# Who casts the first weights, who writes them back, and when the DMA casts and the taps run

### Which function is being tuned?

```python
def reference(x, mem, ...):          # x (16, 2048, 1024) f32, mem (16, 256, 1024)
    mem_k, mem_v = split(rmsnorm(mem, mem_norm_g) @ w_mem_kv)
    for i in range(2):
        h = rmsnorm(x, norm_pre_g[i])
        if i == 0:   # retention: q, k (8 heads of 128, rotated), v (8 of 192), memory queries, gate
            branch, xq, gate = retention_branch(h @ ret_w_in, positions)   # 1024 x 6144
        else:        # u * sigmoid(g), causal depthwise convolution of 31 taps, layernorm, silu
            branch, xq, gate = conv_branch(h @ conv_w_in, ...)             # 1024 x 5632
        xa = memory_attention(xq, mem_k, mem_v)                            # 4 heads of 128
        y = concatenate([branch, xa]) * silu(gate)
        x = x + rmsnorm(y @ w_out[i], norm_post_g[i])                      # 2048 x 1024
    return x
```

### What does the change do?

VectorE keeps the casts of block 0 alone, ScalarE those of blocks 1, 2, 3, 7 and the two memory blocks; GpSimd takes those of blocks 4, 5, 6, 8, 9, 10 and 11, six of them after the rotations and the last within the first chunk. ScalarE writes its own pieces back on its own queue, right after each cast. The DMA casts of `ret_w_out` move from after the rotations to after the last of GpSimd's casts; those of the first `conv_w_in` units from the chunks of the first stage to its end, and each later group takes one unit from its neighbour. Nine of the twelve products of taps move from the rotations to chunks 1 to 3, the last three into the next stage, so `dws` and `eye32` get memory of their own. The loads of the memory rows and constants come after the loads of the first twelve pieces, and `mem_keys` comes before the angles of the next group.

```diff
-        by_vector = [i for i in range(n_first) if blocks[i // 4] in
-                     [("in0", 0, b) for b in (0, 5, 6, 8, 9, 10, 11)]]
+        by_vector = range(4)
+        by_pool = range(n_first - 28, n_first)
...
+        dws = sb("dws", [128, 12 * 32], F32)
+        eye32 = sb("eye32", [128, 32], F32)
...
     # VectorE, layer0
+                    if first:
+                        mem_keys(s)
                     if g + 1 < ng:
                         rope_angles(g + 1)
                     if first:
-                        mem_keys(s)
                         if g == 0:
-                            cast_block(("in0", 0, 5))
...
-                    if g == 0:
-                        cast_block(("in0", 0, 6))
...
     # ScalarE, cast_block
+                        a.wait_ge(s_wca, N.at("wca", n))
+                        a.dma_start(out=w_home(w)[:, 2 * (n % 4):2 * (n % 4) + 2, :], in_=WS[:, n % NWS]
+                                    ).then_inc(s_wsv[n % NWS], 16)
...
-                    if g == 0:
-                        cast_block(("in0", 0, 4))
...
     # GpSimd, layer0
-                        if g == 0:
-                            taps(3 * blk, 3 * blk + 3)
...
                     if g == 0:
-                        casts(0, 2)
+                        for b in (4, 5, 6, 8, 9, 10):
+                            cast_block(("in0", 0, b))
                     if g == min(1, ng - 1):
-                        casts(6, 12)
+                        casts(5, 11)
+                        taps(9, 12)
                     for c in range(NCH):
...
-                        if g == 0:
-                            casts(2 + c, 3 + c)
+                        if g == 0 and c == 0:
+                            cast_block(("in0", 0, 11))
+                            casts(0, 2)
+                        elif g == 0:
+                            taps(3 * c - 3, 3 * c)
...
                     if g == min(1, ng - 1):
-                        casts(12, 15)
+                        casts(11, 15)
+                    if g == 0:
+                        casts(2, 5)
...
+                def cast_block(w):
+
+                    for n in range(4 * bnum[w], 4 * bnum[w] + 4):
+                        p.wait_ge(s_wst[n % 4], 16 * (n // 4 + 1))
+                        p.wait_ge(*w_used(n - NWS))
+                        p.wait_ge(s_wsv[n % NWS], 16 * (n // NWS))
+                        p.tensor_copy(out=WS[:, n % NWS].rearrange("p a b -> p (a b)"), in_=X[1][:, n % 4, :]
+                                      ).then_inc(s_wcp, 1)
+                        N.up("wcp", n)
...
     # SyncE
-                        if 4 <= i < n_first + 4:
+                        if 4 <= i < n_first + 4 and (i - 4 in by_vector or i - 4 in by_pool):
                             w_save(i - 4)
...
+                w_until(("in0", 0, 0))
                 mem_load(0)
...
-                w_until(("in0", 0, 0))
```

More of the change, by code:

```diff
@@ L183, in emit @@
         otmp = a32(37 * KB, D)
-        dws = a32(54 * KB, 12 * 32)
-        eye32 = a32(54 * KB + 1536, 32)
         WO_AT = [[(0, 4, 46), (4, 8, 0), (12, 6, 8), (18, 9, 16), (27, 2, 28), (29, 2, 32), (31, 1, 36)],
@@ L270, in emit @@
         s_wcv = sem("w_cast_vector")
+        s_wcp = sem("w_cast_gpsimd")
         s_wsv = [sem(f"w_saved{i}") for i in range(NWS)]
@@ L329, in wk, with w_home @@
             return WS[:, piece(w, k), k % 2, :]
+        def w_home(w):
+            kind, _, b = w
+            return {"kv": wkv_s, "in0": win_s[0], "in1": win_s[1]}[kind][b]
         def cast_done(n):
-            return (s_wcv, N.at("wcv", n)) if n in by_vector else (s_wca, N.at("wca", n))
+            if n in by_vector:
+                return s_wcv, N.at("wcv", n)
+            return (s_wcp, N.at("wcp", n)) if n in by_pool else (s_wca, N.at("wca", n))
         def w_in(w, k):
@@ L815, in cast_block @@
                         v.wait_ge(s_wst[n % 4], 16 * (n // 4 + 1))
-                        if n >= NWS:
-                            v.wait_ge(*w_used(n - NWS))
-                            v.wait_ge(s_wsv[n % NWS], 16 * (n // NWS))
                         v.tensor_copy(out=WS[:, n % NWS].rearrange("p a b -> p (a b)"), in_=X[1][:, n % 4, :]
@@ L1032, in layer0 @@
                     prob_in(0, g, 0)
-                    if g == 0:
-                        cast_block(("in0", 0, 8))
                     maximum(0, g, 2)
@@ L1038, in layer0 @@
                     maximum(0, g, 3)
-                    if g == 0:
-                        cast_block(("in0", 0, 9))
                     normalise(0, g, 2)
@@ L1044, in layer0 @@
                     prob_in(0, g, 3)
-                    if g == 0:
-                        cast_block(("in0", 0, 10))
                     head(g, 0)
@@ L1063, in layer0 @@
                         minus_mean(g, c, 1)
-                        if g == 0 and c == 0:
-                            cast_block(("in0", 0, 11))
                     tail(g, 1)
@@ L1426, in pool_program @@
                 p.dma_start(out=ones[:], in_=cd["c_ones"]).then_inc(s_ident, 16)
-                p.dma_start(out=eye32, in_=cd["c_eye32"]).then_inc(s_taps, 16)
-                p.dma_start(out=dws, in_=dw_d).then_inc(s_taps, 16)
+                p.dma_start(out=eye32[:], in_=cd["c_eye32"]).then_inc(s_taps, 16)
+                p.dma_start(out=dws[:], in_=dw_d).then_inc(s_taps, 16)
                 p.memset(mhalf[:], -0.5).then_inc(s_fill, 1)
@@ L1510, in taps @@
                                         in0=dws[:, 32 * cb:32 * cb + 32].unsqueeze(2).broadcast_to([128, 32, 32]),
-                                        in1=eye32.unsqueeze(1).broadcast_to([128, 32, 32]), op=ALU.mult
+                                        in1=eye32[:].unsqueeze(1).broadcast_to([128, 32, 32]), op=ALU.mult
                                         ).then_inc(s_fill, 1)
@@ L1529, in sync_program @@
                 issued = [0]
-                def w_home(w):
-                    kind, _, b = w
-                    return {"kv": wkv_s, "in0": win_s[0], "in1": win_s[1]}[kind][b]
                 def w_stage(i):
```

### What does the profiler show before the change?

The page is one execution under the profiler, slowest core; times in us unless marked ns, Lnnn a source line. Parts: engine busy times, 40 slices in busy tenths (PEclk is TensorE's granted clock), DMA queues, the critical chain, the costliest instruction groups (busy, mean ns, idle before and its releaser), DMA issues.

```text
span 2624.1 us, 47115 instructions; the slowest of 8 cores (2587.3 to 2624.1 us)
## 1 busy us (share of the span) xinstructions
PE 2296.4 (88%) x14656; PEld 1106.6 (42%) x14656; DVE 1263.0 (48%) x2967; ACT 1211.6 (46%) x2445; POOL 329.1 (13%) x323
## 2 busy tenths in 40 slices
PE   4627797689999899999898899899899999899997
PEld 2214344234444545444443544544444454544443
DVE  2436464324446666434436556543515655542524
ACT  4325254245462716455462553646354453636344
POOL 2501131000003130100003013100000313100000
PEclk9658899899999999999999999999999999999999
DMA  9998698784865424384865434356674533446473
GB/s 260 238 209 203 130 161 177 111 196 144 221 182 177 133 92 119 107 198 153 207 174 196 121 105 129 130 131 179 185 181 151 171 129 113 145 112 179 161 188 113
DMA packets 259375, 420.69 MB, mean 160 GB/s; under 512 B 36096, under 2 KB 126224, under 8 KB 256960
## 3 DMA queue, kind: packets, MB, share of 16 engines
q1 hardware_dynamic: 232816, 397.47, 52.9%
q0 software_dynamic: 26320, 20.20, 6.2%
HBM read 392.73 MB, written 64.75 MB: 174 GB/s over the span
## 4 chain that ended last, share of the span: by engine, by line
PE 63%; DMA 13%; DVE 9%; issue 5%; ACT 5%; SPq 2%; POOL 2%; DVEq 0%; ACTq 0%; POOLq 0%
PE psum L412 33%; PE psum L585 8%; PE psum L605 8%; PE psum L638 7%; DMA X<-ret_w_in 5%; DMA arena<-glu_s 3%; PE psum L421 2%; DMA arena<-wout_s 2%; DVE small L931 2%; DVE state L952 1%; DMA glu_s<-glu 1%; POOL small L1453 1%; PE psum L647 1%; PE psum L509 1%; ACT arena L1281 1%
## 5 line engine op out<-in xcount | busy, mean ns | idle before, releaser
L412 PE MATMUL psum<-hT,WS 128*128 128x512 bf16 x4096 | 942.1, 383 | 17.2 <-DVE arena L854 15.3
L412 PEld LDWEIGHTS psum<-hT,WS 128*128 128x128 bf16 x4096 | 399.3, 99 | 481.5 <-issue 47.7
L412 PE MATMUL psum<-WS,hT 128*128 128x512 bf16 x1792 | 414.2, 388 | 32.7 <-DVE WS L819 16.6
L1453 POOL TENSOR_TENSOR small<-small,mhalf 128x4 f32<-128x4 f32 (+1 forms) x148 | 118.5, 801 | 2222.7 <-DVE small L825 1568.0
L412 PEld LDWEIGHTS psum<-WS,hT 128*128 128x128 bf16 x1792 | 176.4, 99 | 244.0 <-issue 62.3
L585 PE MATMUL psum<-arena,yT 128*128 128x512 bf16 x1024 | 237.4, 392 | 23.4 <-DMA arena<-wout_s 21.1
L605 PE MATMUL psum<-arena,yT 128*128 128x512 bf16 x1024 | 229.8, 386 | 11.5 <-ACT yT L1261 11.4
L638 PE MATMUL psum<-arena,WD 128*32 128x512 bf16 x3072 | 190.3, 391 | 44.3 <-DMA arena<-glu_s 44.2
L1003 DVE SCALAR_TENSOR_TENSOR glu<-arena,psum 128x512 bf16<-128x512 f32 x96 | 65.9, 686 | 316.9 <-ACT arena L1360 316.9
L1166 ACT ACTIVATE junk<-psum 128x1024 bf16<-128x1024 f32 x64 | 65.4, 1021 | 282.2 <-PE psum L585 165.0
L421 PE MATMUL psum<-ident,arena 128*128 128x128 bf16 x1408 | 104.1, 221 | 86.9 <-DVE arena L891 46.2
(11 more groups left out here) (103 smaller groups left out, 2631.6 us busy)
## 6 DMA issues: line engine op xcount, KB each, us to landing
WS<-win_s SPq DMA_DIRECT2D x688, 256.0 KB, 5.6
arena<-glu_s SPq DMA_DIRECT2D x384, 135.0 KB, 4.2
X<-ret_w_in SPq DMA_DIRECT2D x48, 512.0 KB, 11.6
arena<-wout_s SPq DMA_DIRECT2D x48, 512.0 KB, 6.6
X<-x SPq DMA_DIRECT2D x32, 512.0 KB, 9.5
out<-X SPq DMA_DIRECT2D x32, 512.0 KB, 3.2
arena<-wout_s SPq DMA_DIRECT2D x16, 896.0 KB, 5.6
win_s<-WS SPq DMA_DIRECT2D x48, 256.0 KB, 11.2
```

The source lines that it names most:

```text
L412: ins = t.matmul(out, lhsT=lhs(k), rhs=rhs(k), start=(k == 0), stop=(k == 7))
L1453: p.tensor_tensor(out=x, in0=x, in1=mhalf[:, 0:n], op=ALU.pow).then_inc(s_rstd, 1)
```

### How long did it take before?

| what | value |
| --- | --- |
| median of three runs | 2621.31 us |
| profiled execution | 2625.61 us, span of its slowest core 2624.1 us |
| TensorE busy | 2296.4 us (88%) |
| VectorE, ScalarE, GpSimd busy | 1263.0, 1211.6, 329.1 us |
| chain that ended last | PE 63%, DMA 13%, DVE 9% |
| 30 to 60 us: TensorE busy, clock, DMA share | 18.00 us, 0.83, 1.01 |
| 120 to 160 us: the same | 11.60 us, 0.59, 1.04 |
| 320 to 400 us: the same | 76.21 us, 1.00, 0.87 |

### What did the forecast say?

The staging ring bounds the first stage: 46 us regained, up to 8 lost to GpSimd's casts; with output weights cast later, the product starts 32 us earlier. Less 2 us for convolution casts, this gave 2591 us, range 2557 to 2620.

### What happened to the run time?

The edit hardly moved the run time (-0.48%).

The median over twenty runs is 2613.94 us against 2622.64 us before; the ratio of the two kernels is 0.9952, with a 95% interval of 0.9935 to 0.9968, so the change takes off about 12.6 us. (The medians still hold disturbed runs, which the ratios leave out.) The profiled execution took 2612.22 us, and its slowest core spans 2610.7 us.

The account below looks back on a forecast made before the run.

Parts of the forecast that it names:

- the staging ring: First stage, four slots for f32 weight pieces: seven rounds at the old pace give back 46 us, last piece near 192 us.
- the way from there to the product: First stage, after the last piece: output-weight casts 34 us, next tokens and weights 7, load 22; product near 255 us.
- GpSimd's cast: First stage's ring: at most 1.93 us against VectorE's 0.70, so at most 1.2 us a round, 8 us, lost.
- the new owners: First stage: VectorE freed of 24 casts and taps moved out of the rotations are not what the chain waits for.
- whose DMA has some room; I charge 2 us: Next stage: convolution casts move into it, its DMA has some room, charged at 2 us.
- The rival that did not come: First stage: loads and write-backs fill the DMA engines, product starts at 316 us, whole about 2650 us; no separate chance given.

### Why was the prediction right in the first stage and wrong in the sum?

The prediction was 2591 us, 30 us faster; the change took off 12.6 us (ratio 0.9952, 0.9935 to 0.9968). The direction and the range held, the size did not.

**The main cause of the measured outcome.** Until the third stage's first convolutions the sixteen DMA engines are the tightest limit (busy for 86% of that time before), and the change moves their work instead of removing it. To the third convolution output they are busy for 461.6 us before and 465.7 us after, in the mean of the cores; the casts of f32 weights from HBM to HBM are 160 to 166 us of it. What fell is the engines' idle time, from 76.5 to 62.6 us, and that stretch got 9.8 us shorter (538.2 to 528.4). The casts' share by stage went from 67, 53 and 40 us to 38, 79 and 49 (cut at the first residual additions of stages 1 and 2), and the stages' lengths follow: 31.9 us shorter, then 14.0 and 8.2 longer. Five arrangements of the same work (the change, and four kernels with parts of it put back or taken alone) end this stretch with 459 to 470 us of DMA busy time and 56 to 66 us of idle. The engines are not the only limit: with two thirds of layer 1's casts left out they are busy for 81 us less, and the stretch gets only 26.3 us shorter. Put all casts back in their old places and keep the rest of the change, and the first stage is 17.4 us longer than with the change, the second and third 14.5 and 9.3 shorter; the kernel takes 0.9921 of the time before (0.9883 to 0.9958), no worse than the change.

**Right: the staging ring.** The prediction took the ring of four slots for the bound of the first stage, slowed by the DMA casts beside it, and put the last piece at 192 us and the output product at 255 us. They came at 181 and 257.9 us on the profiled core. That the product is so near is partly luck: the piece came 11 us early, and the way from there to the product took 77 us where the prediction had 63 (34 for the casts of the output weights, 7 for the next tokens and weights beside them, 22 for the load). The casts with those loads beside them took 60 us instead of 41, the last load 16 instead of 22. With the casts deferred in the kernel before, and nothing else changed, the last piece is cast 39 us earlier in the mean and the first stage ends 26.7 us earlier.

**Too high: GpSimd's cast.** Bounded by the tap product at 1.9 us, it takes 1.04 us. With it the sum had rounds of the ring of 13.1 us (11.9 + 1.2); they took 11.4, and so the last piece came earlier than forecast.

**Wrong: that the new owners were not on the chain.** The prediction dismissed VectorE's freed time and the taps taken out of the rotations. With the DMA casts in their old places, the rest of the change ends the first stage 14.5 us earlier, with the last piece at 211.2 us instead of 224.3. Idle DMA time in that stage falls from 12.9 to 1.9 us: the engines run almost without gaps. The two halves give 26.7 and 14.5 us alone and 31.9 together in that stage, so they share most of what was to be had. The part of each single edit within the second half was not measured.

**The step that failed: "whose DMA has some room; I charge 2 us".** This price stood for four blocks of convolution weights whose casts moved out of the first stage into the second, and one out of the second into the third. The two stages got 22.2 us longer (14.0 + 8.2). Of that, the casts by themselves cost about 14 us, not 2: 7.0 + 7.1 us in the kernel before with its casts deferred and nothing else, 6.5 + 7.8 us in the change with its last taps done in the first stage. The other 8 us come with a wait for VectorE that the sum did not hold (below).

There was room: in the stretch that answers to the second stage the engines idled 40.3 us before. But only 17 us of it were used, because TensorE waits for single loads that now stand beside the casts. In its idle time, by what ended it (mean of the cores), the wait for the convolution's copies in the third stage grew from 27.8 to 35.4 us, nearly the whole 8.2. In the second, the wait for output and input weights grew from 9.1 to 12.5 us and that for VectorE from 6.1 to 12.7; TensorE's busy time grew by 4.0 us, with a mean granted clock of 0.93 of full speed instead of 0.96. On the slowest core the casts took 45.6% of the engines in the second stage after 32.3%, the loads of input weights landed in 14.0 us after 11.4, and the stage grew by 22.0 us. With the convolution casts put back, the second and third stages take 157.5 and 182.1 us, as before, and the first gives 21.5 us back. With two thirds of layer 1's casts left out, the second stage is down to 157.0 us, though VectorE's wait was shorter there too.

ScalarE's write-backs moved 6.29 MB to a queue of their own, and the busy time of all queues stayed within 1% of before (465.7 against 461.6 us): the new queue brought no engine time. This agrees with the Trainium skill, "DMA: Bandwidth & Descriptors", section "Issuing engines are not separate DMA queues": DMAs of all issuing engines run on the same sixteen and interleave.

**Not seen: the taps that moved into the second stage.** Three of GpSimd's products of taps, after the issue of the DMA casts, hold one VectorE operation on the angles for 9.71 us on every core, where it took 0.64 before; with these products done in the first stage it takes 0.64 us again. By the trace, 8.6 us of the first stage's gain are gone when the angles are done (31.4 us before them, 22.8 after). What this costs hangs on the casts. With the convolution casts put back, alone or with all others, an operation is still held for 9.6 us, and yet the second stage takes 157.5 and 157.4 us: TensorE waits 13.3 us for VectorE and no longer for its output weights (0.1 us or less, 9.1 before). Beside the moved casts both waits stand: without that for VectorE the change's second stage is 7.6 us shorter, and its third ends 2.3 us earlier in a single trace each; over whole runs the two can't be told apart (0.9928, 0.9897 to 0.9959, against 0.9952).

**The rival that did not come.** Slower, at 2650 us, needed a ring that wasn't relieved. It was, and both halves of the change contributed.

What stays open is the later gain: by the same traces the cores end the third stage 9.6 us earlier in the mean and the whole 19.8 us earlier; the other 10 us fall in stages 8, 9, 12 and 16, where the granted clock is 0.01 to 0.02 higher, and no run took them apart. Open too is how much of the last 56 to 66 us of idle DMA time another order could fill. The slower reads when all loads of layer 1 use the same slices (fourth stage 166.7 us instead of 152.4) were not followed further.

### What carries over to other kernels?

Deferring a transfer doesn't remove it: what it gains is the idle DMA time that it fills. So add up busy and idle time of the DMA engines over all stages until the last moved transfer has landed, not over the stage that gets relieved; here 31.9 us of a stage became 9.8 us of the whole stretch. Charge the receiving stage by its rows: the queue's time per MB, and which single load TensorE waits for there.

When work moves to GpSimd, look at which VectorE operations run in the same stretch, and put it where VectorE waits anyway.

### What did the hardware show that was not expected?

- A VectorE `tensor_scalar` of 128x256 f32 in SBUF, 0.64 us beside the issue of DMAs by GpSimd, took 9.71 us when three GpSimd `tensor_tensor` products of 128x1024 followed that issue, and ended 0.16 us after the last of them. It began 2.8 us ahead of the first product, beside the issue; the issue alone left it at 0.64 us, and what held it in those 2.8 us isn't shown. The Trainium skill, "SBUF — State Buffer", section "Who interferes with whom", says that VectorE in a two-port mode and GpSimd share a port pair that the first to issue holds for its whole instruction. The trace agrees that one blocks the other, but VectorE was held over three instructions in a row, not one. With two thirds of layer 1's casts left out, another operation on the angles was held over two of the three products, 4.2 to 4.5 us.
- GpSimd casts 128x1024 from f32 to bf16 in 1.04 us, ScalarE in 1.06 and VectorE in 0.69.
- The DMA casts from HBM to HBM take 160 us of sixteen engines for 20.2 MB written, as the packets' durations sum up: 126 GB/s by the bf16 bytes written, 252 by the f32 bytes read. The first 90 us of the kernel before, without large casts, moved 251 to 275 GB/s.
- Loads of the same size that all read the same slices of the weights landed in 8.7 us instead of 5.8 between 1220 and 1420 us (medians of one core).
